# Gated linear attention: logits, triangular sums and decay products on TensorE rearranged

## The diff under test

The weights of z are stored three times side by side (96 columns), so that z comes out three times below itself. Rows 0 to 31 and 64 to 95 hold its float32r part, rows 32 to 63 the remainder; the up-weights carry high part, high part, remainder, and two rows of bias (high part, remainder). One float32r pass over 98 rows makes each logit. The logs are split in two float32r parts, and each triangular sum is two passes. The copies of `tri` and of the up-weights to float32r are new on ScalarE. `decays` is cut in four, each behind a quarter of piece 4's products; the sums move from pieces 3, 4, 5, 6 to 3, 5, 6, 7. The z weights and the up-weights come prepared from memory, in one transfer each.

```diff
+    Z_ROWS, UP_ROWS, OF_LO = 6 * RANK, 6 * RANK + 2, 2 * RANK
-    tri = st.sb("tri", [P, 4, P])
+    tri = st.sb("tri", [P, 4, P], F32R)
-        sp.dma_start(wz[:], A.gla_w_in[0][:, z0:z0 + 2 * RANK].rearrange("(k p) n -> p k n", p=P)
-                     ).then_inc(wz_ready, 16)
-        sp.wait_ge(cleared, 1)
-        for r in range(2):
-            sp.dma_start(up[RANK * r:RANK * (r + 1), r, :], A.gla_w_gate_up[0][r]).then_inc(small_in, 16)
-        sp.dma_start(up[2 * RANK:2 * RANK + 1, :, :], A.gla_b_gate).then_inc(small_in, 16)
+        sp.dma_start(wz, A.gla_wz_laid.rearrange("(k p) n -> p k n", p=P)).then_inc(wz_ready, 16)
+        sp.dma_start(up_raw, A.gla_up_laid).then_inc(up_in, 16)
...
         def low_rank():
-                mm = three_passes(pe, more[0:2 * RANK, 0, 0:S], wz_parts, hT, lambda x: x[:, k, :],
+                mm = three_passes(pe, more[0:Z_ROWS, 0, 0:S], wz_parts, hT, lambda x: x[:, k, :],
         def logits():
-            pe.wait_ge(small_in, 16 * 4)
-            pe.wait_ge(z_moved, 2)
+            pe.wait_ge(up_ready, 1)
+            pe.wait_ge(z_moved, 3)
-        def decays():
-            pe.wait_ge(made, 1)
-            pe.wait_ge(logg_done, 4)
-            for r in range(2):
-                for h in range(GLA_H):
-                    for t in range(T):
+        def decays(part):
+            if part == 0:
+                pe.wait_ge(made, 1)
+                pe.wait_ge(logg_done, 4)
+            r, pair = part // 2, part % 2
+            for h in (2 * pair, 2 * pair + 1):
+                for t in range(T):
...
         def sum_up(n):
+            pe.wait_ge(made, 2)
+            pe.wait_ge(logg_split, 2 * t + r + 1)
             for m in range(2):
-                mm = pe.matmul(sums_of(n)[:, m, :], tri[:, 2 * r + m, :], logg[:, t, r, :], start=True,
-                               stop=True)
+                pe.matmul(sums_of(n)[:, m, :], tri[:, 2 * r + m, :], logg_hi[:, t, r, :], start=True, stop=False)
+                mm = pe.matmul(sums_of(n)[:, m, :], tri[:, 2 * r + m, :], logg_lo[:, t, r, :], start=False, stop=True)
...
+                    if p == 4:
+                        decays(2 * kk + t)
...
             if p == 3:
-                decays()
-            if 3 <= p <= 6:
-                sum_up(p - 3)
+                sum_up(0)
+            if 5 <= p <= 7:
+                sum_up(p - 4)
...
# ScalarE, end of sizes()
+            for n in range(4):
+                act.wait_ge(logg_done, n + 1)
+                act.activation(logg_hi[:, n // 2, n % 2, :], logg[:, n // 2, n % 2, :], ACT.Copy).then_inc(logg_hi_done, 1)
# ScalarE, loop over p, after split(p)
+            if p == 1:
+                act.wait_ge(up_in, 16)
+                act.activation(up[:], up_raw, ACT.Copy).then_inc(up_hi, 1)
+            if p == 2:
+                act.wait_ge(z_done, 1)
+                act.activation(zT[0:Z_ROWS, :], more[0:Z_ROWS, 0, 0:S], ACT.Copy).then_inc(z_hi, 1)
+                act.wait_ge(made, 1)
+                act.activation(tri[:], tri_raw[:], ACT.Copy).then_inc(made, 1)
# VectorE
         def gates():
-            dve.wait_ge(z_done, 1)
-            dve.tensor_copy(zT[0:2 * RANK, :], more[0:2 * RANK, 0, 0:S]).then_inc(z_moved, 1)
             for n in range(4):
                 dve.wait_ge(ln_done, n + 1)
                 dve.scalar_tensor_tensor(out=logg[:, n // 2, n % 2, :], in0=logit(n), scalar=0.0,
                                          in1=temp[:, n, :], op0=ALU.min,
                                          op1=ALU.subtract).then_inc(logg_done, 1)
+                if n:
+                    split_gates(n - 1)
+            split_gates(3)
+        def split_gates(n):
+            dve.wait_ge(logg_hi_done, n + 1)
+            rest_of(dve, logg_lo[:, n // 2, n % 2, :], logg[:, n // 2, n % 2, :],
+                    logg_hi[:, n // 2, n % 2, :]).then_inc(logg_split, 1)
+        def ready_rows():                       # called in the loop at p == 1, after lower(p)
+            dve.wait_ge(up_hi, 1)
+            rows = slice(2 * OF_LO, UP_ROWS - 1)
+            rest_of(dve, up[rows], up_raw[rows], up[rows]).then_inc(up_ready, 1)
+        def low_z():                            # called in the loop at p == 2, after lower(p)
+            dve.wait_ge(z_hi, 1)
+            rows = slice(OF_LO, 2 * OF_LO)
+            rest_of(dve, zT[rows, :], more[rows, 0, 0:S], zT[rows, :]).then_inc(z_moved, 1)
```

More of the change, by code:

```diff
@@ L990, in chunk_order, with gla @@
     return j // 2 % 2, 2 * (j // 4) + j % 2
-def gla(nc, K, st, A, memory, csum, before, gain, own_panels, out_panels, following, recycled):
+def gla(nc, K, st, A, memory, csum, csum_at, before, gain, own_panels, out_panels, following, recycled):
+    Z_ROWS, UP_ROWS, OF_LO = 6 * RANK, 6 * RANK + 2, 2 * RANK
     KINDS = ("k", "q", "v", "v", "gate", "gate")
@@ L1022, in gla, with first @@
     with ExitStack() as early:
[L1023 to L1030, removed]
+        def first(name, shape, dt=F32):
+            return early.enter_context(nc.sbuf_tensor(f"{st.name}_{name}", shape, dt))
+        wz_parts = Parts(early, nc, f"{st.name}_wz", [P, KC, Z_ROWS])
+        tri_raw = first("tri_raw", [P, 4, P])
+        up = first("up", [UP_ROWS, 2, HALF], F32R)
+        zT = first("zT", [UP_ROWS, S], F32R)
     oT = Parts(st.mem, nc, f"{st.name}_oT", [P, KC, S])
@@ L1040, in gla @@
     o = logg[:].rearrange("p t r n -> p (t r n)").rearrange("p (t h d) -> p t h d", t=T, h=GLA_H)
+    up_raw = csum[0:UP_ROWS, 0:D].rearrange("p (r n) -> p r n", r=2)
+    wz = csum[:, D:D + KC * Z_ROWS].rearrange("p (k n) -> p k n", k=KC)
+    temp = csum[:, 4 * D:6 * D].rearrange("p (a n) -> p a n", a=4)
+    logg_hi, logg_lo = (nc.alloc_sbuf_tensor_at(f"{st.name}_logg_{n}", [P, T, 2, HALF], F32R, offset=csum_at + 2 * D * 4 * a)
+                        for a, n in enumerate(("hi", "lo")))
     def grown(n):
@@ L1059, in update @@
         return more[:, bank, column:column + S]
-    (wz_ready, small_in, cleared, z_done, z_moved, logit_done, ln_done, logg_done) = map(
-        st.sem, ("wz_ready", "small_in", "cleared", "z_done", "z_moved", "logit_done", "ln_done",
-                 "logg_done"))
+    (wz_ready, small_in, up_hi, up_ready, z_done, z_hi, z_moved, logit_done, ln_done, logg_done, logg_split) = map(
+        st.sem, ("wz_ready", "small_in", "up_hi", "up_ready", "z_done", "z_hi", "z_moved", "logit_done", "ln_done",
+                 "logg_done", "logg_split"))
+    logg_hi_done, up_in = st.sem("logg_hi_done"), st.sem("up_in")
     (hi_done, split_done, piece_used, bank_free, made, decayed, summed, exped, ke_done, kd_done, qe_done,
@@ L1102, in gpsimd @@
         before.left(pool)
-        own(pool.memset(tri[:], 1.0 / 16.0))
+        own(pool.memset(tri_raw[:], 1.0 / 16.0))
         own(pool.memset(which[:], 1.0 / 16.0))
@@ L1108, in keep @@
                                    pattern=[[step, where]], channel_multiplier=mult))
[L1110 to L1113, removed]
+        keep(tri_raw[:, 0, :], P, 0, -1, 1, ALU.is_ge)
+        keep(tri_raw[:, 1, :], P, 0, 1, -1, ALU.is_gt)
+        keep(tri_raw[:, 2, :], P, 0, 1, -1, ALU.is_ge)
+        keep(tri_raw[:, 3, :], P, 0, -1, 1, ALU.is_gt)
         for m in range(4):
-            own(pool.affine_select(out=tri[:, m, CHUNK:P], in_=tri[:, m, CHUNK:P],
+            own(pool.affine_select(out=tri_raw[:, m, CHUNK:P], in_=tri_raw[:, m, CHUNK:P],
                                    compare_op=ALU.is_ge, fill=0.0, base=-CHUNK,
                                    pattern=[[0, CHUNK]], channel_multiplier=1))
-            own(pool.affine_select(out=tri[:, m, 0:CHUNK], in_=tri[:, m, 0:CHUNK],
+            own(pool.affine_select(out=tri_raw[:, m, 0:CHUNK], in_=tri_raw[:, m, 0:CHUNK],
                                    compare_op=ALU.is_gt, fill=0.0, base=CHUNK,
@@ L1142, in logits @@
                           stop=True).then_inc(logit_done, 1)
-        def decays():
-            pe.wait_ge(made, 1)
-            pe.wait_ge(logg_done, 4)
-            for r in range(2):
-                for h in range(GLA_H):
-                    for t in range(T):
[L1150 to L1153, removed]
+        def decays(part):
[5 more added lines that the diff above has]
+                for t in range(T):
+                    c = (r * GLA_H + h) * N_CHUNKS + 2 * t
+                    mm = pe.matmul(more[:, 0, c:c + 2], logg[:, t, r, h * P:(h + 1) * P], which[:],
+                                   start=True, stop=True)
+            if part == 3:
+                mm.then_inc(decayed, 1)
         def sum_up(n):
@@ L1317, in sizes @@
                 own(act.activation(temp[:, n, :], logit(n), ACT.Abs))
-            own(act.activation(temp[:], temp[:], ACT.Exp, scale=-1.0))
+            own(act.activation(temp, temp, ACT.Exp, scale=-1.0))
             for n in range(4):
                 act.activation(temp[:, n, :], temp[:, n, :], ACT.Ln, bias=1.0).then_inc(ln_done, 1)
+            for n in range(4):
```

(42 more changed lines are left out.)

## What the kernel has to compute

```python
proj = h @ w_in                                    # h 256x1024
q, k, v, r, z = split(proj)                        # z: 2 directions x rank 16
logit = einsum('bsir,ire->bsie', z, w_gate_up) + b_gate
logg = log_sigmoid(logit) / 16                     # per direction 256x512
# per chunk of 64 tokens:
b = cumsum(logg, axis=3)
qe = q * exp(b); ke = k * exp(-b); kd = k * exp(b_last - b)
decay = exp(b_last)                                # carries the state from chunk to chunk
```

## The kernel as it stood

| what | us |
|---|---|
| time, median of 3 (lowest to highest) | 2357.69 (2357.37 to 2359.58) |
| profiled execution, its own time | 2355.64 |
| span of the profiled execution | 2354.0 |
| TensorE busy (share of span) | 2107.6 (90%) |
| VectorE busy | 1600.3 (68%) |
| ScalarE busy | 806.8 (34%) |
| gated linear attention, on the span's clock | about 308 to 456 |

### Its profile

One profiled execution on the slowest core, in us unless ns is written; L12 is line 12 of the kernel. 1 busy time (PEld: TensorE's weight loads), 2 busy tenths in 40 slices (PEclk: granted clock), 3 DMA queues, 4 the chain that ended last, 5 costly groups with the idle time before them and its releaser, 6 DMA issues.

```text
span 2354.0 us, 25057 instructions
## 1 busy us (share of the span) xinstructions
PE 2107.6 (90%) x8878; PEld 1365.8 (58%) x8878; DVE 1600.3 (68%) x3314; ACT 806.8 (34%) x1745; POOL 565.9 (24%) x611
## 2 busy tenths in 40 slices
PE   8899999999999999997788778999999986887877
PEld 6688877889888665553333333687665542333333
DVE  7688955688967477765776675556586577667755
ACT  5644454544455322222122212455232212221222
POOL 1000010000003024333333333002133433333431
PEclk9999999999999999999999999999999999999889
DMA  8188933588854579999999999854699999999997
GB/s 289 73 306 320 354 115 116 191 317 320 324 179 143 203 267 415 421 421 422 421 421 421 422 421 421 340 197 158 233 382 421 421 421 422 421 421 421 421 421 303
DMA packets 161355, 772.80 MB, mean 328 GB/s; under 512 B 12983, under 2 KB 13367, under 8 KB 89566
## 3 DMA queue, kind: packets, MB, share of 16 engines
q0 software_dynamic: 80640, 587.24, 60.5%
q1 hardware_dynamic: 80606, 184.17, 21.9%
HBM read 770.27 MB, written 1.10 MB: 328 GB/s over the span
## 4 chain that ended last, share of the span: by engine, by line
PE 28%; DMA 28%; DVE 5%; issue 1%; ACT 1%; POOL 0%; another core or an unknown queue 0%; DVEq 0%; POOLq 0%; ACTq 0%
DMA ring<-in_experts_uv_dram,experts_at 16%; PE experts_first L3179 9%; PE experts_fourth L3179 8%; DMA experts_v_slot<-in_experts_uv_dram,experts_at 8%; DMA experts_spare<-in_experts_uv_dram,experts_at 5%; PE experts_fourth L3160 2%; PE mix_sums L233 2%; PE mix_sums L234 1%; PE mix_sums L235 1%; PE experts_first L3133 1%; PE experts_second L3133 1%; DVE ring L2845 1%; PE experts_first L3160 1%; ACT experts_diagonal L3030 1%; DVE experts_v_slot L2845 1%
## 5 line engine op out<-in xcount | busy, mean ns | idle before, releaser
L3030 ACT ACTIVATE experts_diagonal<-ident,experts_weight 128x128 f32<-128x128 f32 x488 | 155.9, 390 | 630.9 <-DVE experts_weight L2900 621.6
L2646 POOL DMA_INDIRECT ring<-in_experts_uv_dram,experts_at x248 | 234.3, 945 | 365.8 <-PE experts_first L3179 192.2
L3179 PE MATMUL experts_first<-ring,experts_diagonal 128*128 128x512 f32 x560 | 266.4, 625 | 48.8 <-ACT experts_diagonal L3030 48.8
L228 DVE TENSOR_TENSOR early_w_lo<-ring,early_w_hi 128x1024 fp32r<-128x1024 f32 x196 | 245.0, 1261 | 95.5 <-ACT early_w_hi L2296 53.4
L3179 PE MATMUL experts_fourth<-ring,experts_diagonal 128*128 128x512 f32 x432 | 214.1, 646 | 47.7 <-ACT experts_diagonal L3030 47.7
L2845 DVE CUSTOM_DVE_ANT_0 ring<-ring,experts_third 128x1024 f32<-128x1024 f32 x140 | 170.5, 1218 | 103.2 <-DMA ring<-in_experts_uv_dram,experts_at 102.2
L3179 PEld LDWEIGHTS experts_first<-ring,experts_diagonal 128*128 128x128 f32 x560 | 109.4, 200 | 187.5 <-issue 126.8
L3179 PE MATMUL experts_fourth<-experts_v_slot,experts_diagonal 128*128 128x512 f32 x368 | 181.7, 639 | 35.1 <-ACT experts_diagonal L3030 32.7
L2845 DVE CUSTOM_DVE_ANT_0 ring<-ring,experts_second 128x1024 f32<-128x1024 f32 x108 | 131.8, 1220 | 89.4 <-DMA ring<-in_experts_uv_dram,experts_at 88.3
L3179 PEld LDWEIGHTS experts_fourth<-ring,experts_diagonal 128*128 128x128 f32 x432 | 87.6, 207 | 170.8 <-issue 111.4
L2845 DVE CUSTOM_DVE_ANT_0 experts_v_slot<-experts_v_slot,experts_second 128x1024 f32<-128x1024 f32 x92 | 112.3, 1220 | 85.0 <-DMA experts_v_slot<-in_experts_uv_dram,experts_at 84.9
(11 more groups left out here) (554 smaller groups left out, 4700.1 us busy)
## 6 DMA issues: line engine op xcount, KB each, us to landing
mlp_ada_rows<-in_ada_turned_dram POOLq DMA_DIRECT2D x48, 1024.0 KB, 8.5
ring<-in_w_in_dram SPq DMA_DIRECT2D x19, 2048.0 KB, 8.3
ring<-in_mlp_w_in_dram SPq DMA_DIRECT2D x16, 2048.0 KB, 11.6
ring<-in_mlp_w_out_dram SPq DMA_DIRECT2D x16, 2048.0 KB, 10.6
ring<-in_gla_w_in_dram SPq DMA_DIRECT2D x6, 2048.0 KB, 9.1
ring<-in_w_out_dram SPq DMA_DIRECT2D x4, 2048.0 KB, 7.7
ring<-in_w_query_dram SPq DMA_DIRECT2D x4, 2048.0 KB, 8.1
experts_v_slot<-in_w_query_dram SPq DMA_DIRECT2D x4, 2048.0 KB, 13.0
```

The lines of the kernel that those rows point to most:

```text
L228: return dve.tensor_tensor(out_lo, a, hi.bitcast(F32), ALU.subtract)
L2646: pool.indirect_dma_start(pair(i), None, rows, bass.IndirectOffsetOnAxis(ap=at[:, n, j:j + 1], axis=0)).then_inc(pair_in[slot[i]], 16)
L3030: act.activation(diagonal[:, i % TOPK, :], K.ident[:], ACT.Copy, scale=weight[:, n, i % TOPK:i % TOPK + 1]).then_inc(diagonal_ready, 1)
L3179: mm = pe.matmul(y[n // PH][:, b, :], diagonal[:, j, :], v_row(i)[:, b * HALF:(b + 1) * HALF], start=n % PH == 0 and j == 0, stop=False, s ...
```

## Forecast, written ahead of the run

TensorE was taken as the bound; its saving, about 6.4 us plus up to 4.5 from the clock, becomes a wait. Piece 4 ends at 341.5 against 339.2, later sums return 2.4: about zero, 2357.2 us, range 2352.5 to 2361.5.

## Timing with the edit

The edit hardly moved the run time (+0.17%).

| | before | after |
|---|---|---|
| time, median us (runs) | 2357.69 (15) | 2362.27 (15) |
| ratio, 95% interval | | 1.0017 (1.0009 to 1.0025) |
| profiled execution, its own time | 2355.64 | 2363.18 |

What follows compares the result with a forecast made beforehand.

Steps and rivals of the forecast that it cites:

- TensorE sets the pace here: From piece 0 on TensorE shows no idle time and the other engines work in its shadow, with one close exception.
- the work saved: Logits 0.9 us instead of 4.0, four pairs of triangular sums 3.3 us less; in all about 6.4 us.
- The low clock of the logits: Up to 4.5 us more saved, which passes lose while the clock stands at 0.50 behind the float32 work.
- the threefold z weights would make TensorE wait about 1.5 us: Before the logits: transfer, copy and remainder of the z weights grow by about 1.5 us, so TensorE waits.
- TensorE would run out of work and idle some 8 us around one pair of sums: Ahead of piece 4: TensorE out of work at about 324.6, idle some 8 us; piece 4's split ready near 333.3.
- restarts piece 4 at a low clock. Piece 4 with its decay products then ends near 341.5: After the idle time, piece 4 restarts at a low clock and ends near 341.5 against 339.2 in the kernel before.
- the decay products only move: Placing the decay products elsewhere saves no TensorE work; no cost was given for the move.
- The strongest way to the other side: Shorter copy chain and a clock that holds: TensorE keeps most of the saving, 2352 us; faster by over 0.2%: 0.17.

Runs made afterwards that it cites:

- kernel with block and fill: Changed kernel with the decay products in one block behind piece 3 and 26 dummy passes of 128x512 ahead of that block: 2355.75 us, ratio 0.9993.
- kernel with float32 sums: Changed kernel with the triangular sums in float32 again and no split of the logs: 2350.53 us, ratio 0.9974 to the kernel before.

## Review

### Why the prediction was wrong

The main cause of the slower time: the changed kernel splits the gate logs on ScalarE and VectorE between the logs and the weights of piece 4 (the projection runs in 24 pieces of weights, counted from 0). TensorE, which had become faster, waited for that chain, empty for 4.47 us ahead of the first triangular sum and for 3.30 us behind it. Its clock fell to half some 0.7 us behind the first of the two, and it stayed there for some 20 us through pieces 4 and 5, which took 16.9 us. With the same waits but 33 products of zeros in the empty time, the clock stayed full, the two pieces took 9.2 us, and the kernel took 2351.81 us, 0.9975 of the kernel before (0.9966 to 0.9985), where the change alone has 1.0017 (1.0009 to 1.0025). The 7.7 us that the low clock cost are more than the loss that was measured.

The prediction said 2357.2 us and no change, at most 2361.5; measured were 2362.27 us and about 4.0 us more. Point by point:

- That TensorE sets the pace here held for the kernel before, and so did the work saved: the logits took 0.94 us (0.9 was said) instead of 4.0, each later pair of sums 0.93 instead of 1.72. The low clock of the logits, at 0.50 from about 319.8 to 326.6 before, was gone: the clock was 1.00 until 332.
- That the threefold z weights would make TensorE wait about 1.5 us held: 1.68 us, with a copy of 0.84 us instead of 0.42 behind a longer transfer.
- That TensorE would run out of work and idle some 8 us around one pair of sums held: 4.47 + 3.30 = 7.8 us. Piece 4 was put 25.1 us behind the first product of piece 0 and began at 26.0.
- The step that failed is the size of one term: "restarts piece 4 at a low clock. Piece 4 with its decay products then ends near 341.5". From the 333.3 us at which its weights were to be ready that leaves 8.2 us for piece 4, about 2 more than the 6.3 that it takes at full clock (334.55 to 340.89 with the empty time filled), and nothing for piece 5. Measured on the same start, piece 4 ended at 346.2: it took 11.9 us, and piece 5 took 4.9 instead of 2.9. The term was 7.7 us and not 2. These 5.7 us and the 0.9 by which piece 4 began late are 6.6 of the 6.9 us by which the stage grew, where the sum had come to zero. (The piece 4 that it compares with ended at 338.98 in the kernel before, and not at 339.2; that is a small part.)
- Why the term was so large: the prediction shows no row for its 2 us. The low stretches of the kernel before lasted some 6.8 and 3.4 us, and only products of 512 columns followed. Here the decay products of 2 columns were put between the products of piece 4, a move that the prediction put at nothing ("the decay products only move"). With them back in one block ahead of the sum, and nothing else undone, the clock still fell but was back within piece 4, the stage was 4.0 us shorter, and the kernel took 2357.29 us, the same as before (ratio 1.0002, 0.9993 to 1.0011). With the empty time filled the interleaved products did no harm, so the interleaving alone is not the cause. These runs fit that it keeps a clock low that is already low; no run kept the same waits and left the decay products out.
- The strongest way to the other side named the right condition, that the clock holds, and gave 2352 us for it. With the empty time filled, and the chain as long as it was, the kernel took 2351.81. That the numbers meet so closely is in part luck: the way rested on keeping most of the saving, while the stage reached its first transposes, the mark behind piece 7, only 0.8 us ahead of the kernel before (43.4 against 44.2). With the log split left out the chain is shorter, the clock holds too, and the kernel took 2350.53 us, the transposes 1.8 us ahead.

The Trainium skill, "TensorE: Matmul & The Clock Gate", section "HAM oscillation — how this bites in real kernels", describes work that restarts at the lower clock after each wait. The trace agrees for piece 4: the clock was 1.00 up to 332, 0.57 from 332 to 336, which is the first sum and most of the second empty stretch, and 0.50 when piece 4 began. The same page of the Trainium skill, section "What's actually happening", says that "activity releases the throttle". Here the measurement decides: from 344 to 348 TensorE's records fill 4.00 of 4.00 us, and the clock is 0.50.

What stays open: each kernel was profiled once, so where a low stretch begins and ends is known from one execution of each; only the mean clock, 0.961 to 0.965 in all 15 runs of the changed kernel and 0.965 to 0.970 in the 10 with the empty time filled, is known for every run. Nor do the rows tell why the stage lost more (6.9 us) than the ratio says (4.0): the MLP behind the stage, whose code is the same, took 2.6 us less after than before, and up to 5.1 us less in the kernels of the experiments. The fill covered both empty stretches, so what the second alone would do is not known. The wait for the z weights was read from the rows and not tried by itself.

### What to carry to other kernels

When TensorE's own work is made shorter, look for the chain on the other engines that it will then wait for, and price the wait twice: the empty time, and the work behind it at half clock until the clock is back. Products with few columns did not bring a low clock back here, so do not put them into the first work behind a wait. Where the wait cannot be taken away, try filling it with dummy products: here this turned 1.0017 into 0.9975, and leaving out the split that made the wait gave 0.9974, although its products were dearer.

### What the runs showed of the hardware

- A busy TensorE can be at the lower level of its clock (1.2 instead of 2.4 GHz). In the changed kernel the clock was 0.50 from 340 to 352, 12 us that its records filled without a gap. Piece 4 took most of that stretch: 12 passes of 512 columns, and behind every three of them 8 records of 2 columns.
- The same mix begun at full clock held 1.00 for its whole length (6.3 us). But the 2-column products in one unbroken block of 3.6 us, begun at full clock, were followed by about 3 us of low clock.
- In the changed kernel the clock fell some 0.7 us behind an empty stretch of 4.47 us; with the decay products in one block it fell some 5.1 us into a stretch of 6.26 us. Stretches of 2.98 and 0.56 us around a float32 sum left it at 1.00.
- The length of an empty stretch does not settle it. Behind a wait of 1.89 us for the z weights the clock was low from about 313.4 to 316.8 in the profiled execution of the kernel with block and fill (0.67 over 312 to 316, 0.90 over 316 to 320); behind the same wait of 1.86 us, in the kernel with float32 sums, it stayed at 1.00.
